# RWKV-7 block on eight cores: a new order in the stage that projects a core's own tokens

**Profiler page.** One profiled execution on the slowest core, in us unless ns is written; L12 is line 12 of the kernel. 1 busy time (PEld: TensorE's weight loads), 2 busy tenths in 40 slices (PEclk: granted clock), 3 DMA queues, 4 the chain that ended last, 5 costly groups with the idle time before them and its releaser, 6 DMA issues. The chain is left out here.

```text
span 1459.2 us, 38140 instructions; the slowest of 8 cores (1424.9 to 1459.2 us)
## 1 busy us (share of the span) xinstructions
PE 1311.5 (90%) x15749; PEld 1168.6 (80%) x15749; DVE 981.4 (67%) x1529; ACT 798.4 (55%) x1439; POOL 557.7 (38%) x487
## 2 busy tenths in 40 slices
PE   2998898889879999977799999999999989999996
PEld 2897787778867778867688999999998777998885
DVE  5356877787799733328566777777777645777776
ACT  3466566667665411324276777777765424544444
POOL 3113323332464332633344455445544430243332
PEclk8999999999989999989799999999999999999999
DMA  6633652664568664253444223322411109366650
GB/s 154 136 40 96 123 109 83 110 113 82 143 158 199 177 174 131 80 159 93 161 146 133 68 83 90 90 82 69 133 48 51 45 30 247 83 176 176 174 173 30
DMA packets 152057, 169.62 MB, mean 116 GB/s; under 512 B 8830, under 2 KB 134990, under 8 KB 151886
## 3 DMA queue, kind: packets, MB, share of 16 engines
q1 hardware_dynamic: 151886, 167.18, 43.4%
HBM read 115.11 MB, written 52.04 MB: 115 GB/s over the span
## 5 line engine op out<-in xcount | busy, mean ns | idle before, releaser
L1644 DVE CAST_PREDICATED xb<-masks_memory,bank_inv 128x512 f16<-128x512 uint32 x176 | 121.4, 709 | 53.3 <-PE bank_inv L1686 52.2
L587 POOL TENSOR_TENSOR arena<-arena 128x256 f32<-128x256 f32 x64 | 52.7, 824 | 246.9 <-ACT arena L728 188.8
L2338 POOL TENSOR_TENSOR w_split<-w_raw,w_split 128x1024 fp32r<-128x1024 f32 x22 | 77.6, 3529 | 164.6 <-ACT w_split L2454 164.6
L1117 PE MATMUL pK<-mix_even,weights 128*128 128x256 f32 x768 | 118.1, 308 | 12.0 <-DVE weights L975 10.1
L1117 PEld LDWEIGHTS pK<-mix_even,weights 128*128 128x128 f32 x768 | 107.3, 205 | 15.5 <-DVE weights L975 10.5
L1117 PE MATMUL pK<-mix_odd,weights 128*128 128x256 f32 x768 | 117.0, 305 | 2.3 <-POOL mix_odd L596 2.3
L1612 ACT ACTIVATE mix_raw<-bank_inv 128x512 f16<-128x512 f32 x150 | 86.2, 597 | 48.6 <-PE bank_inv L1672 47.9
L1117 PEld LDWEIGHTS pK<-mix_odd,weights 128*128 128x128 f32 x768 | 106.1, 203 | 5.6 <-POOL mix_odd L596 3.1
L900 DVE SCALAR_TENSOR_TENSOR mix_raw<-mix_raw,vec,y_both 128x256 f32<-128x256 f32 x128 | 80.5, 692 | 0.6
L1874 POOL TENSOR_TENSOR z<-zc,ones_head 128x512 f32<-128x512 f32 x30 | 31.8, 1060 | 123.6 <-DVE zc L2016 123.6
L1962 ACT ACTIVATE res<-bank_sol 128x512 bf16<-128x512 f32 x96 | 57.3, 597 | 28.2 <-PE bank_sol L2141 15.0
(11 more groups left out here) (356 smaller groups left out, 3912.7 us busy)
## 6 DMA issues: line engine op xcount, KB each, us to landing
scratch_rows<-arena SPq DMA_DIRECT2D x64, 386.0 KB, 4.3
w_raw<-in_ffn_w_in_dram SPq DMA_DIRECT2D x44, 512.0 KB, 6.7
first_rows<-scratch_rows SPq DMA_DIRECT2D x16, 772.0 KB, 5.4
rows<-scratch_rows SPq DMA_DIRECT2D x16, 772.0 KB, 5.8
w_raw<-in_ffn_w_out_dram SPq DMA_DIRECT2D x22, 512.0 KB, 8.5
xb<-in_x_dram SPq DMA_DIRECT2D x8, 1024.0 KB, 16.7
y_normed<-y_both SPq DMA_DIRECT2D x8, 1024.0 KB, 16.7
y_both<-y_normed SPq DMA_DIRECT2D x7, 1028.0 KB, 9.1
```

The source lines that it names most:

```text
L587: G.tensor_tensor(out_rows[i][:, :, SA:SA + C], kk[i][:, :].rearrange("q (c t) -> q c t", t=C), ex[i][:, PRE, :, 0:C], ALU.mult).then_inc( ...
L1117: mm = T_.matmul(pK[p % 2][:, 0:T], wk[:, x, p, q, :], mix[tt % 2][:, y, q, :], start=(q == 0 and j == 0), stop=(q == KC - 1 and j == 2))
L1644: V.copy_predicated(self.halves_of_heads(table, m, part), self.halves(mask.bitcast(u32), m, part).unsqueeze(1).to_broadcast([P, self.GH, s ...
L2338: nc.gpsimd.tensor_tensor(split(f % 2, LO, OUT), raw[slot(f)][:, OUT, :], split(f % 2, HI, OUT).bitcast(f32), ALU.subtract).then_inc(w_lo_ ...
```

**Starting point.**

- time, median of 3 runs: 1459.19 us (1456.6 to 1470.34)
- profiled execution: 1460.96 us, span of its slowest core 1459.2 us (others from 1424.9)
- TensorE busy: 1311.5 us, 90%
- VectorE, ScalarE, GpSimd busy: 981.4, 798.4, 557.7 us
- last matmul of stage one, first of the own stage: 627.6, 633.2 us
- last matmul of the own stage, first of the recurrence: 703.8, 708.0 us

**Reference program.**

```python
# one layer; D = 1024, S = 2048, 16 heads of 64, all float32
xx = shift_right(x, 1) - x                       # x is normed
xr, xw, xk, xv, xa, xg = (x + xx * mu[c] for c in range(6))
r, k, v = xr @ w_rkv[0], xk @ w_rkv[1], xv @ w_rkv[2]
w = -softplus(-(w0 + tanh(xw @ w1) @ w2)) - 0.5
a = sigmoid(a0 + (xa @ a1) @ a2)
g = sigmoid(xg @ g1) @ g2                        # the gate: two products
kk = normalised(k * k_k);  k = k * (1 + (a - 1) * k_a)
# per token: state = state * exp(-exp(w)) + (state @ -kk) (kk * a)^T + v k^T;  y = state @ r
y = group_norm(y) * ln_w + ln_b
bonus = sum(r * k * r_k) * v
h = x + rms_norm(((y + bonus) * g) @ w_o)
out = h + rms_norm(conv_ffn(rms_norm(h)))        # D_FF = 2816
```

**Patch.**

- The gate's first product (24 matmuls) is issued at the end of stage one, directly behind the last values, into a bank of its own; its tanh, ScalarE's copy and VectorE's low half come first in the own stage.
- The low halves of the receptance's weight panels are made on VectorE instead of GpSimd. The scaling of the gate's rows by `ln_w` and the identity copies go from VectorE to ScalarE, chunk 0's diagonal tile from GpSimd to VectorE.
- The own values are loaded in two halves with a semaphore each, the first half ahead of all other loads. Panel 2 of the weights is loaded in stage one.
- Chunk 1's rows and values are loaded in the own stage, into a place reserved for them.
- The semaphores' credits, a block of their own before, are given at the program's start. The wait for the stores of the values moves from the end of stage one to the load queue of the own stage; the last three stores of the own rows are awaited in the recurrence.
- The table of the inverse is spread over more parts and begins later for the first group of heads (part 8, not 6) and earlier for the second (13, not 14).

```diff
--- before
+++ after
@@ stage one, the end of TensorE's work
+                def hidden_of_gate():
+                    pe.wait_ge(za_taken, CREDIT + KC * NT)
+                    pe.wait_ge(own.mix_lo, 1)
+                    pe.wait_ge(own.g_lo, 1)
+                    for q in range(KC):
+                        for j, (x, y) in enumerate(PASSES):
+                            mm = T_.matmul(own.hid_bank[:, 0:TO], own.g1_split[x][:, q, :], own.mix[0][y][:, q, :],
+                                           start=(q == 0 and j == 0), stop=(q == KC - 1 and j == 2))
+                    mm.then_inc(own.hid_made, 1)
+
                 all_slots(slot)
+                hidden_of_gate()
...
@@ own stage
-        credit(nc, credited)
...
-        BEGIN = (6, 14)
-        R_PARTS, HID_PARTS = 4, 2
-        parts_of = [("hid", 0, n) for n in range(HID_PARTS)]
+        BEGIN = (8, 13)
+        R_PARTS = 4
+        parts_of = []
...
@@ own stage, the load queue
+                for stored in own.values_stored:
+                    sp.wait_ge(stored, CREDIT + 16 * S // TK)
+                load_v(0)
                 load_first(nc, sp, 0)
-                sp.dma_start(v_tok, v_dram[FIRST:NCH, :, :].rearrange("n q d -> q n d")).then_inc(v_loaded, 16)
-                load_wr(2)
                 load_first(nc, sp, 1)
                 load_wr(3)
+                load_v(1)
+                load_wr(4)
+                sp.wait_ge(hid_made, 1)
+                load_second(nc, sp)
...
@@ own stage, GpSimd
-                low_wr(1)
-
-                def do_own(kind, p, n):
-                    if kind == "r" and n == 0 and 0 < p < KC - 1:
-                        low_wr(p + 1)
-
-                all_parts(do_own, lambda name, g: inverse.on_pool(pool, name, 0, g))
+                def do_inverse(name, g):
+                    if name == "m_lo":
+                        inverse.on_pool(pool, name, 0, g)
+
+                all_parts(lambda kind, p, n: None, do_inverse)
...
@@ own stage, ScalarE
-                        nc.scalar.activation(gS[i][:, :], pG[:, 0:T], ACT.Copy).then_inc(g_taken, 1)
+                        act.wait_ge(rows_ready, CREDIT + p - 1)
+                        nc.scalar.activation(gS[i][:, :], pG[:, 0:T], ACT.Copy)
+                        act.wait_ge(rows_stored[p % ROW_SLOTS], CREDIT + 16 * (p // ROW_SLOTS))
+                        for row, part in zip(row_parts(p % ROW_SLOTS), (ahead, own_tokens)):
+                            last = nc.scalar.activation(row(SG), part(pG), ACT.Copy, scale=k.vec[:, LN_W + p:LN_W + p + 1])
+                        last.then_inc(g_taken, 1)
...
@@ own stage, VectorE
+                    if kind == "r" and n == 1 and 0 < p < KC - 1:
+                        low_wr(p + 1)
...
+                def low_wr(p):
+                    dve.wait_ge(wr_hi, CREDIT + p)
+                    V.tensor_tensor(wr[p % 2][LO], wr_raw[p % 4], wr[p % 2][HI].bitcast(f32), ALU.subtract).then_inc(wr_lo, 1)
 
                 def do_inverse(name, g):
                     if name == "b":
                         dve.wait_ge(cleared_att, g + 1)
+                    if name == "tT":
+                        inverse.diagonal(dve, V, 0, g)
                     inverse.on_dve(dve, name, 0, g)
...
@@ recurrence, the load queue
                 for i in range(NI):
-                    if i > 0:
+                    if i > 1:
```

More of the change, by code:

```diff
@@ L92, in __init__ @@
         self.heads = sb("heads", [P, KC * (TO + 1)])
+        with nc.sbuf_tensor("rows_second", [P, 2 * OT], f32) as second:
+            self.rows_second = second
         self.mix_even = sb("mix_even", [P, 2 * OT], f32r)
@@ L118, in __init__ @@
         late_raw = weights.arena[:, 0:D]
-        self.wr = [by_inputs(v) for v in (weights.panels[4], weights.panels[3], weights.panels[5], late_raw)]
+        self.wr = [by_inputs(v) for v in (weights.panels[4], weights.panels[3], late_raw, weights.panels[5])]
+        self.rows_second = weights.rows_second[:, 0:KC * ROW].rearrange("q (c r) -> q c r", c=KC)
+        self.vals_second = weights.rows_second[:, KC * ROW:KC * (ROW + P)].rearrange("q (c t) -> q c t", c=KC)
         self.shared = InverseTiles.before_recurrence(weights)
@@ L131, in __init__, with csem @@
         self.g_hi, self.g_lo, self.e_ready = sem("g12_hi"), sem("g12_lo"), sem("e_ready")
-        self.wr_first_hi, self.wr_first_lo = sem("wr_first_hi"), sem("wr_first_lo")
-        self.y_loaded, self.g1_loaded, self.g2_loaded = sem("y_own_loaded"), sem("g1_loaded"), sem("g2_loaded")
+        self.y_loaded, self.g_loaded = sem("y_own_loaded"), sem("g12_loaded")
         self.ek_loaded = sem("ek_loaded")
         self.wr_loaded = [sem(f"wr_loaded{i}") for i in range(self.WR_SLOTS)]
+        self.hid_made = sem("hid_g_made")
+        self.values_stored = [sem(f"v_stored{i}") for i in range(TK // P * D // 512)]
+        self.credited = []
+        def csem(n):
+            self.credited.append(sem(n))
+            return self.credited[-1]
+        self.wr_hi = csem("wr_hi"); self.wr_lo = csem("wr_lo")
+        self.r_made = csem("r_made"); self.g_made = csem("g_made"); self.v_turned = csem("v_turned"); self.r_taken = csem("r_taken")
+        self.g_taken = csem("g_taken"); self.v_taken = csem("v_own_taken"); self.rk_ready = csem("rk_ready")
+        self.bonus_made = csem("bonus_made"); self.r_rows_ready = csem("own_r_rows_ready")
+        self.bv_ready = csem("bv_ready"); self.rows_ready = csem("own_rows_ready")
+        self.rows_stored = [csem(f"own_rows_stored{i}") for i in range(self.ROW_SLOTS)]
 class LateWeights:
@@ L352, in project_keys_values @@
         pH = pX[0]
+        own.hid_bank = pZa
         credited = []
@@ L370, in project_keys_values @@
         rows_stored = [csem(f"rows_stored{i}") for i in range(2)]; own_stored = [csem(f"own_stored{i}") for i in range(2)]
-        v_made = csem("v_made"); v_taken = csem("v_taken"); v_stored = [csem(f"v_stored{i}") for i in range(BLOCKS)]
+        v_made = csem("v_made"); v_taken = csem("v_taken"); v_stored = own.values_stored
+        credited.extend(v_stored)
         yv_loaded = [csem(f"yv_loaded{s}") for s in range(2)]
@@ L493, in load_own @@
                         sp.dma_start(own.g1, a["rwkv_g1"][0, :, :].rearrange("(c p) f -> p c f", p=P))\
-                          .then_inc(own.g1_loaded, 16)
-                        sp.dma_start(own.g2, a["rwkv_g2"][0, :, :]).then_inc(own.g2_loaded, 16)
+                          .then_inc(own.g_loaded, 16)
+                        sp.dma_start(own.g2, a["rwkv_g2"][0, :, :]).then_inc(own.g_loaded, 16)
                     if n == 14:
@@ L507, in load_own @@
                     p = n - (BLOCKS * NT - 5)
-                    if 0 <= p < 2:
+                    if 0 <= p < 3:
                         sp.wait_ge(mix_lo, CREDIT + 4 * NT)
+                        if p == 2:
+                            sp.wait_ge(own.mix_lo, 1)
                         sp.dma_start(own.wr_early if p == 0 else own.wr[p], wr_dram[:, :, p * P:(p + 1) * P])\
@@ L633, in slot @@
                     if block == BLOCKS * NT - 2:
-                        pool.wait_ge(own.wr_first_hi, 1)
+                        pool.wait_ge(own.g_hi, 3)
                         G.tensor_tensor(own.wr_first[LO], own.wr_early, own.wr_first[HI].bitcast(f32), ALU.subtract)\
-                         .then_inc(own.wr_first_lo, 1)
+                         .then_inc(own.g_lo, 1)
                 all_slots(slot)
@@ L768, in own_part @@
                         act.wait_ge(z_made, CREDIT + KC * NT)
-                        act.wait_ge(own.g1_loaded, 16)
+                        act.wait_ge(own.g_loaded, 32)
                         high_own(own.g1_split[HI], own.g1, own.g_hi)
-                        act.wait_ge(own.g2_loaded, 16)
                         high_own(own.g2_split[HI], own.g2, own.g_hi)
@@ L783, in own_part @@
                         act.wait_ge(own.wr_loaded[0], 16)
-                        high_own(own.wr_first[HI], own.wr_early, own.wr_first_hi)
+                        high_own(own.wr_first[HI], own.wr_early, own.g_hi)
                 def high_value_panel(q):
@@ L1226, in project_own @@
         wr = [own.wr_first, [v.rearrange("p (c f) -> p c f", c=KC) for v in take(2)]]
-        g1, g2, mix = own.g1_split, own.g2_split, own.mix
+        g2, mix = own.g2_split, own.mix
         at_v = next(parts)
@@ L1242, in project_own @@
         pR, pG, pT, pB = ps("pR"), ps("pG"), ps("pT"), ps("pB")
[L1243 to L1252, removed]
-        hid_hi = sem("hid_g_hi"); hid_lo = sem("hid_g_lo")
[L1254 to L1258, removed]
-        credit(nc, credited)
-        GATE, REC = 0, 1
+        pH = own.hid_bank
+        wr_hi, wr_lo, r_made, g_made, v_turned, r_taken, g_taken, v_taken = (
+            own.wr_hi, own.wr_lo, own.r_made, own.g_made, own.v_turned, own.r_taken, own.g_taken, own.v_taken)
+        rk_ready, bonus_made, r_rows_ready, bv_ready, rows_ready, rows_stored, hid_made = (
```

(58 more changed lines are left out.)

67 lines of the change are left out of this document (27 added, 40 removed).

**Outcome.** Run time went down by 1.4%.

The changed kernel takes 1432.66 us in the median, the kernel before 1456.6 us in the runs of both. The ratio is 0.9863 with a 95% interval of 0.9816 to 0.9911: 1.4% or 20 us faster, with 13 to 27 us possible. The ratio is formed from fast runs alone and so is not that of the two medians (one of the changed kernel's five runs took 1480.42 us, with four cores at a granted clock of about 0.89).

A forecast was written before the change was run, and what follows sets the result against it. TensorE was taken to set the own stage's pace, held up by waits: gap and product 5, values 3.9, VectorE stalls 6.6, chunk 1 3.8, together 19 us, less 1 us for VectorE's splits: 1459 - 18 = 1441 us, range 1431 to 1452.

The forecast's parts named there:

- a risk: Own stage, in the case against the forecast: the inverse, which now begins later, hangs over the end; no size of its own.
- The gate's first product in front of the gap between the blocks: Change of blocks into the own stage: product runs before the gap, credits and stores' wait pass under it; 5 of 10.4 us.
- The wait for the own values: Own stage, gate's second product: wait put down to one semaphore and a load queued behind chunk 0's first rows; 3.9 us goes.
- VectorE's stalls: Own stage: TensorE's longest wait for VectorE and about 2 us of smaller ones go; 6.6 us.
- The row scalings of 4.69 us: Own stage: two VectorE row scalings while GpSimd splits a weight panel in 2.37 us, read as engines holding each other up.
- The wait of 4.6 us: Own stage: a product of the inverse waits 4.6 us for VectorE, busy with two row scalings; forecast to go.
- VectorE's extra work: Own stage: seven splits of about 1.15 us, 8 us in all, against shed scalings and identity copies; 1 us charged.
- The case named against the forecast: Own stage: VectorE is the short engine, splits take 2.37 us each (17 us), stage gains nothing, 1465 us; no separate chance given.
- The wait for chunk 1's rows: Start of the recurrence, behind the next change of blocks: TensorE's wait for chunk 1's rows goes; 3.8 us.

**Why the prediction was right in its number and wrong in most of its terms.**

The forecast was 1441 us, 18 us less than 1459, "faster by over 1%" at 0.72. Measured were 1432.66 us against 1456.6 in the paired runs, a ratio of 0.9863 or 20 us. The size is right, and the place, the own stage and the start of the recurrence. Most of the terms are not, so that the size is right is luck.

**The main cause is the new division of work together with the new table of the inverse's steps.** With both put back into the changed kernel the stretch from the last value product of stage one to the recurrence's first product took 75.1 us against 61.7, and 79.3 in the kernel before: they are worth 13.4 us in the finished kernel, where the whole change gained 17.6 on this stretch. The table alone put back cost 8.3 us, the division alone 5.9. The step that failed here is that the forecast gave the table nothing and mentioned it only as a risk. The 13.4 us are not a share of the 17.6: 4.1 of them are waits which the kernel before did not have (2.4 us more for chunk 0's data, 1.7 for VectorE's half of the gate's rows) and which the old table and division make only together with the new boundary and loads. Common to both is the wait for VectorE in the inverse, 5.6 us in the mean of the cores before and 0.4 after. The new table and division were not put into the kernel before, so what they give there is open.

**The gate's first product in front of the gap between the blocks: 5 us forecast.** The mechanism is seen: from the last value product to the first receptance product it is 4.6 us, not 10.9. But with this product alone put back behind the gap the stretch stayed at 61.5 us. With a block for a semaphore credit and the wait for the stores put back too it was 63.5. Behind the border TensorE comes to the loads; what it gains it waits there. The step that failed is taking a gap's length for its worth without asking which wait comes next.

**The wait for the own values: all 3.9 us forecast to go; 3.7 measured** with the old order of the loads put back. The size holds for the changed kernel, but the wait did not go: 1.8 us of it are left, at the transposes of the values. The old kernel's wait of 3.9 was that of its slowest core and 2.7 in the mean.

**VectorE's stalls: 6.6 us forecast, by taking the splits from GpSimd.** That the engines hold each other up is shown: with the splits back on GpSimd, VectorE's operations on two columns took about 700 ns instead of 154 to 221. The Trainium skill states this in "SBUF — State Buffer", section "Who interferes with whom": a VectorE instruction with two SBUF inputs contends with a GpSimd instruction that reads SBUF, and whoever comes first blocks the other. These lengths agree with it. The row scalings of 4.69 us from which the forecast read the hold-up have one tensor input, so they are no example of that rule. The sum went wrong in what of it reaches TensorE: 2.0 us by the splits in the changed kernel, 0.9 in the kernel before, neither clear of the scatter between executions. The wait of 4.6 us had three GpSimd instructions behind it (diagonal tile, split, low half of the inverse), and it took the old table to put it on the path: with the old division but the new table TensorE waited 0.8 us in the mean for VectorE in the inverse, with the old table but the new division 1.3, with both old 5.6.

**VectorE's extra work: 1 us charged.** Seven splits took 8.5 us, as the row of the larger split let expect. But VectorE's busy time in the stretch fell from 50.4 to 42.6 us in the mean: on the slowest core it gave 14.0 us of scalings and copies away, and operations that had run beside GpSimd's splits got shorter. The case named against the forecast, that a split takes GpSimd's 2.4 us on VectorE too and nothing is gained, did not occur: one took 1.23 us.

**The wait for chunk 1's rows: 3.8 us forecast.** With their load put back into the recurrence TensorE waited 4.0 us for them, the recurrence took 3.0 us longer and the own stage 0.5 less: 2.5 net.

**The clock was left out of the sum.** TensorE's busy time for the same matmuls fell from 56.7 to 50.9 us, at a mean granted clock of 0.87 and then 0.98. That is 5.8 of the 17.6 us. Weighted by the granted clock at each moment, the busy time comes to the same 50 us in both. It is not a cause beside the others but what fewer and shorter waits brought: the four kernels made from the changed one that waited longest, 10 to 16 us in place of 7.6, had a clock of 0.95 to 0.90, down to 55.2 us busy with both old table and old division. The forecast counted waits alone; over the stretch 5.8 us of busy time went with 11.8 us of idle time.

**The gap in front of the recurrence was left out too.** It fell from 4.2 to 2.8 us on all eight cores, which is 1.4 of the 11.8 us. No kernel puts it back; that the last three stores are now awaited later is a likely cause, not a shown one.

So a right sum stood on one term of the right size (the values), one near (chunk 1), two oversized ones (gap, splits), and some that were missing (table with the rest of the division, clock, the gap in front of the recurrence). They cancelled.

What stays open: within the table, the later beginning and the wider steps were not separated. With the old table TensorE waited 4.4 us more for chunk 0's data and 3.4 us more between the inverse's steps; which of the two parts of the table made which wait is not shown. Parts were only taken out of the finished kernel, and except for the splits none was put into the kernel before. The 7 us by which stage one ended earlier in the profiled execution are most likely none of the change: a single kernel with the old first stage ended it at 605.6 us.

**What to carry to other kernels.**

When small dependent steps are placed among independent products by a table, the table, that is the distance between the steps and the part at which they begin, can be worth more than moving work. Here, in the finished kernel, they were 8.3 us, more than moving any one load or product. Price a wait that you remove by the wait that comes next, and put single parts back into the finished kernel to learn what each is worth there; some of that worth is cover for waits that the other parts would make. Waits of TensorE also cost through the granted clock of the matmuls behind them, so compare its busy time for the same matmuls and not its idle time alone.

**What the runs showed of the hardware.**

A VectorE instruction on two columns grew from 154 to 695 ns in the mean when GpSimd ran 2.4 us subtractions of 128x1024 beside it. Its length says nothing of its size then. Moving 8.5 us of splits from GpSimd onto VectorE left VectorE less busy, not more: 42.6 us with the splits, 45.1 without them.

At the same 600 matmuls TensorE's busy time followed the granted clock from 50.9 us (0.98) to 57.2 us (0.85). In the kernel before, the clock was at its lower level of 1.2 GHz in parts of the stage behind the idle border and behind the idle time in front of the recurrence (0.66 in the mean of 630 to 640 us, 0.50 from 710 to 720 us).
